# Modulation columns of a two-block transformer: products over transposed weights, reduced on VectorE

## The edit

From piece 4 on, the modulation weights are stored transposed: a half holds 256 output columns, 128 to a partition block, each with all 1024 inputs in a row. The conditioning vector is sent to all 128 partitions by a DMA that repeats it (0.5 MB written, once for each block) and activated there by ScalarE. VectorE takes two 128x1024 tiles per half, multiplies each by the vector, sums along the row and starts the sum with the bias, in one fused instruction that leaves a finished column; the products overwrite the weights in the ring. The matmuls and the separate addition of the bias are gone for pieces 4 to 23. Pieces 0 to 3 are made as before, with their sums moved to the arena.

```diff
+        if j < 4:
+            add(f"ada{j}" + "ab"[x], "ada_w", (512 * x, 512 * x + 512), (512 * j, 512 * j + 512))
+        elif j < 12:
+            add(f"ada{j}" + "ab"[x], "ada_w", None, (512 * j + 256 * x, 512 * j + 256 * x + 256))
...
+        conds = (sz[:, :, :].rearrange("p i n -> p (i n)"), tmp2[:, :])
...
-            def ada(j):            # TensorE
-                yield
-                columns()
-                yield
-                yield
-                cols.append(j)
-                yield
...
+            act.dma_start(conds[0], ins["c"].broadcast_to([128, D])).then_inc(l_c.up(0), 16)
             e.wait_ge(l_vec, 0)
             fn(cact[:, 0:8], vcol("c", 0, 8), ACT.Silu).then_inc(silu_c.up(0))
-            fn(cact[:, 8:16], vcol("c_2", 0, 8), ACT.Silu).then_inc(silu_c.up(1))
+            e.wait_ge(l_c, 0)
+            fn(conds[0], conds[0], ACT.Silu).then_inc(silu_c.up(1))
...
+            act.dma_start(conds[1], ins["c2"].broadcast_to([128, D])).then_inc(l_c.up(1), 16)
             gather()
             for u in range(42):
+                if u == 2:
+                    e.wait_ge(l_c, 1)
+                    fn(conds[1], conds[1], ACT.Silu).then_inc(silu_c.up(2))
...
+            def matvec(j):         # VectorE
+                for x in range(2):
+                    name = ada_name(j) + "ab"[x]
+                    w = raw(name, 2)
+                    for i in range(2):
+                        f = 4 * j + 2 * x + i
+                        e.wait_ge(loaded(name), name)
+                        e.wait_ge(silu_c, 1 + j // 12)
+                        e.wait_ge(l_vec, 0)
+                        dve.tensor_tensor_reduce(w[:, i, :], w[:, i, :], conds[j // 12], 1.0, vcol("ada_b", f), ALU.mult, ALU.add,
+                                                 adaT[:, f:f + 1]).then_inc(ada_d.up((j, 2 * x + i)))
+                        yield
...
-            gln, gad = conv_norm(), chain(*[ada(j) for j in range(4, 10)])
+            gln, gad = conv_norm(), chain(*[matvec(j) for j in range(4, 10)])
...
-            gad = chain(*[ada(j) for j in range(10, 24)])
+            gad = chain(*[matvec(j) for j in range(10, 24)])
```

More of the change, by code:

```diff
@@ L34 @@
 NCONST = 128 * len(CONSTS) + 64 * len(BLOCKS)
-VECS = [("c", 8), ("c_2", 8), ("ada_b", 48), ("ada_b_2", 48), ("norm1_g", 8), ("norm2_g", 8), ("q_norm_g", 3),
+VECS = [("c", 8), ("ada_b", 48), ("ada_b_2", 48), ("norm1_g", 8), ("norm2_g", 8), ("q_norm_g", 3),
         ("kv_norm_g", 2), ("conv_w", 124), ("conv_b", 4), ("conv_ln_g", 4), ("conv_ln_b", 4), ("final_norm_g", 8),
@@ L61, in add, with half @@
         out.append((name, src, rows, cols))
+    def half(j, x):
+        if j < 4:
+            add(f"ada{j}" + "ab"[x], "ada_w", (512 * x, 512 * x + 512), (512 * j, 512 * j + 512))
+        elif j < 12:
+            add(f"ada{j}" + "ab"[x], "ada_w", None, (512 * j + 256 * x, 512 * j + 256 * x + 256))
+        else:
+            c = 512 * (j % 6) + 256 * x
+            add(f"ada2_{j // 6 - 2}_{j % 6}" + "ab"[x], f"ada_w_2.{j // 6 - 2}", None, (c, c + 256))
     def ada(a, b):
@@ L65, in ada @@
             for x in range(2):
[L66 to L71, removed]
+                half(j, x)
     def halves(name, src, c0, c1, rows=D, n=256):
@@ L75, in halves @@
             add(name + x, src, (0, rows), (c, c + n))
-    def half(j, x):
-        add(f"ada{j}" + "ab"[x], "ada_w", (512 * x, 512 * x + 512), (512 * j, 512 * j + 512))
     for x in range(2):
@@ L106, in chunks @@
         while h < 28 and 36 * h <= 26 * u:
[L107 to L112, removed]
+            half(10 + h // 2, h % 2)
             h += 1
@@ L147, in sizes @@
             continue
-        n = sum(b - a for a, b in cols) * ((rows[1] - rows[0]) // 128 if rows else 1)
+        n = sum(b - a for a, b in cols) * ((rows[1] - rows[0] if rows else D) // 128)
         out[name] = (at, n)
@@ L315, in build_program @@
         adaT = sb("adaT", [128, 96])
-        cact = sb("cact", [128, 16])
+        cact = sb("cact", [128, 8])
         modA = sb("modA", [128, 8])
@@ L320, in build_program @@
         small = sb("small", [128, 1024])
-        tmpb = sb("tmpb", [128, 512])
-        tmpc = sb("tmpc", [128, 512])
+        tmp2 = sb("tmp2", [128, 1024])
+        tmpb, tmpc = tmp2[:, 0:512], tmp2[:, 512:1024]
         sqn = sb("sqn", [128, 512])
@@ L359, in build_program @@
             wsl = sb1("wsl", [128, 40])
-        accs = [sz[:, 2 * i:2 * i + 2, :].rearrange("p i n -> p (i n)") for i in range(2)]
+        conds = (sz[:, :, :].rearrange("p i n -> p (i n)"), tmp2[:, :])
         banks = [ctx.enter_context(nc.psum_tensor(f"bank{i}", [128, 512], F32)) for i in range(8)]
@@ L381, in build_program @@
         epsc = vcol("eps")
+        accs = [A[:, 12000 + 512 * i:12512 + 512 * i] for i in range(2)]
         qlat = A[:, 2048:2816].rearrange("p (k t) -> p k t", k=3)
@@ L402, in build_program @@
         apt = [eflat[:, 512 * i:512 * i + 512].rearrange("p (k t) -> p k t", k=2) for i in range(2)]
-        sc3 = halves(tmpb[:, :])
+        sc3 = halves(tmpb)
         cosT = small[64:96, 258:514]
@@ L476, in build_program @@
         l_over = [sig(f"l_over{i}", [f"ov{j}" for j in (i, i + 4)], 16) for i in G4]
+        l_c = sig("l_c", H2, 16)
         l_out = sig("l_out", G4, 16)
@@ L482, in loaded @@
             return l_slot[ORDER.index(name) % NLOAD]
-        silu_c = sig("silu_c", range(2))
+        silu_c = sig("silu_c", range(3))
         rope_d = sig("rope_d", ["pos", "ang"] + [(f, i) for f in "cs" for i in K8] + ["posc", 0, 1])
@@ L490, in build_program @@
         root_a = sig("root_a", [(u, n) for u in range(5) for n in range(4 if u == 2 else 2)])
-        ada_acc = sig("ada_acc", [(j, k) for j in range(2, 24) for k in K8])
+        ada_acc = sig("ada_acc", [(j, k) for j in range(2, 4) for k in K8])
         ada_pe = sig("ada_pe", [(0, "a"), (0, "b"), (1, "a"), (1, "b")])
         ada_row = sig("ada_row", H2)
-        ada_col = sig("ada_col", [0, 2, 3, 1] + list(range(4, 24)))
-        ada_out = sig("ada_out", [0, 2, 3, 1] + list(range(4, 24)))
+        ada_col = sig("ada_col", [0, 2, 3, 1])
+        ada_out = sig("ada_out", [0, 2, 3, 1])
+        ada_d = sig("ada_d", [(j, t) for j in range(4, 24) for t in G4])
         mod_d = sig("mod_d", [(u, i) for u in G4 for i in range((4, 2, 3, 2)[u])])
@@ L650, in freed_by @@
                     return [(ada_pe, (j, name[-1]))]
-                return [(ada_acc, (j, 7 if name[-1] == "b" else 3))]
+                if j < 4:
+                    return [(ada_acc, (j, 7 if name[-1] == "b" else 3))]
+                return [(ada_d, (j, 3 if name[-1] == "b" else 1))]
             if name in SPLIT:
@@ L1342, in norm @@
                     e.wait_ge(cs_a, (g, q, 0))
-                    mm(p[:, :], C("ones"), tmpb[:, :]).then_inc(cs_p.up((g, f"s{q}")))
+                    mm(p[:, :], C("ones"), tmpb).then_inc(cs_p.up((g, f"s{q}")))
                     until(7, (cs_a, (g, q, 1)))
@@ L1537, in tensor_program @@
             each(gx)
-            columns()
-            gln, gad = conv_norm(), chain(*[ada(j) for j in range(4, 10)])
-            weave(tiles4("wo", 0, oT1, [(at_o, 7)]), (gln, 1), (gad, 0.5))
+            gln = conv_norm()
+            weave(tiles4("wo", 0, oT1, [(at_o, 7)]), (gln, 1))
             each(gln)
[L1542 to L1545, removed]
+            each(tiles4("wco", 8, cacc, [(cn_a, ("s", 3))]))
+            each(w_out())
             route()
@@ L1563, in tensor_program @@
                     down(u - 2)
-                for _ in range(matvec_steps(u)):
-                    next(gad, None)
                 if 11 <= u and (u - 11) % 8 < 4:
                     scatter((u - 11) // 8, (u - 11) % 8)
-            warm(1, 1)
-            columns()
-            warm(1, 1)
+            warm(1, 2)
             stat2()
@@ L1823, in high_down @@
                 if u < 2:
-                    e.wait_ge(ada_acc, (9, 7))
+                    e.wait_ge(ada_d, (9, 3))
                 else:
@@ L2012, in norm @@
                     e.wait_ge(cs_p, (g, f"s{q}"))
-                    fn(tmpb[:, :], banks[7][:, :], ACT.Ln, 1.0 / 128, epsc).then_inc(cs_a.up((g, q, 1)))
+                    fn(tmpb, banks[7][:, :], ACT.Ln, 1.0 / 128, epsc).then_inc(cs_a.up((g, q, 1)))
                     e.wait_ge(cs_a, (g, q, 1))
-                    fn(tmpb[:, :], tmpb[:, :], ACT.Exp, -0.5).then_inc(cs_a.up((g, q, 2)))
+                    fn(tmpb, tmpb, ACT.Exp, -0.5).then_inc(cs_a.up((g, q, 2)))
                 def square_out(q):
@@ L2020, in square_out @@
                         e.wait_ge(cs_d, (g, "n0") if q else (g - 1, "n1"))
-                    fn(tmpb[:, :], banks[6][:, :], ACT.Square).then_inc(cs_a.up((g, q, 0)))
+                    fn(tmpb, banks[6][:, :], ACT.Square).then_inc(cs_a.up((g, q, 0)))
                 def high_out(q):
@@ L2307, in ada @@
                     if k == 0:
-                        e.wait_ge(silu_c, 1)
-                        if j >= 4:
```

(27 more changed lines are left out.)

## What the kernel has to compute

```python
# first block: 6 x 1024 columns; the second: 3 x 1024 columns in each of two layers
mod = silu(c) @ ada_w[l] + ada_b[l]
sh1, sc1, gt1, sh2, sc2, gt2 = split(mod, 6)
h = rmsnorm(x, norm1_g[l]) * (1.0 + sc1) + sh1
x = x + gt1 * mixer(h)                    # attention, convolution, gates
h = rmsnorm(x, norm2_g[l]) * (1.0 + sc2) + sh2
x = x + gt2 * hierarchical_moe(h)         # 32 experts

cond = silu(c_2)
for i in range(2):                        # gated delta rule, then forgetting attention
    mod = cond @ ada_w_2[i] + ada_b_2[i]
    shift, scale, gate = split(mod, 3)
    h = rmsnorm_2(x, norm_w_2[i]) * (1 + scale) + shift
    x = x + gate * mixer_2(h)
```

## Baseline

| what | value |
|---|---|
| time, median of 3 runs | 1130.97 us (1127.99 to 1132.86) |
| span of the profiled execution | 1125.3 us |
| TensorE busy | 1045.9 us (93%) |
| VectorE busy | 672.3 us (60%) |
| ScalarE busy | 531.0 us (47%) |
| GpSimd busy | 503.0 us (45%) |
| accumulation on VectorE into `sz`, 128x512 | 154 times, 139.4 us, mean 905 ns |
| idle time of TensorE ended by expert weights | 6.6 us |
| DMA | 186.27 MB, mean 166 GB/s |

### Profiler output for the unedited kernel

One profiled execution on the slowest core, in us unless ns is written; L12 is line 12 of the kernel. 1 busy time (PEld: TensorE's weight loads), 2 busy tenths in 40 slices (PEclk: granted clock), 3 DMA queues, 4 the chain that ended last, 5 costly groups with the idle time before them and its releaser, 6 DMA issues. The chain is left out here.

```text
span 1125.3 us, 20809 instructions
## 1 busy us (share of the span) xinstructions
PE 1045.9 (93%) x8330; PEld 921.9 (82%) x8330; DVE 672.3 (60%) x1425; ACT 531.0 (47%) x1171; POOL 503.0 (45%) x416
## 2 busy tenths in 40 slices
PE   6989989999989899998889999999899988999996
PEld 3787779888878788887788889899788978888885
DVE  5889783865746666676745535725545354555574
ACT  3534445204323322235685757656734544565543
POOL 0652351200535444654784664655442437455441
PEclk9999999999999999999999999999999998999999
DMA  9634325938499999633223222222211223333311
GB/s 366 237 107 189 113 75 204 395 136 337 189 372 346 399 387 390 265 117 139 103 87 114 76 76 77 81 109 79 111 39 39 76 84 125 132 113 117 146 39 38
DMA packets 25873, 186.27 MB, mean 166 GB/s; under 512 B 4145, under 2 KB 4913, under 8 KB 5681
## 3 DMA queue, kind: packets, MB, share of 16 engines
q1 hardware_dynamic: 24192, 184.77, 43.0%
q10 hardware_dynamic: 432, 0.18, 0.1%
q0 software_dynamic: 1152, 0.00, 0.1%
HBM read 196.47 MB, written 1.05 MB: 176 GB/s over the span
## 5 line engine op out<-in xcount | busy, mean ns | idle before, releaser
L3160 POOL TENSOR_TENSOR wL<-ring,wH 128x512 fp32r<-128x512 f32 x210 | 277.1, 1333 | 272.3 <-ACT wH L1614 271.9
L710 PE MATMUL bank<-xH,wH 128*128 128x256 f32 x832 | 257.5, 310 | 10.1 <-DVE xL L2267 3.4
L710 PE MATMUL bank<-xH,wL 128*128 128x256 f32 x832 | 237.0, 285 | 0.0
L710 PE MATMUL bank<-xL,wH 128*128 128x256 f32 x832 | 237.0, 285 | 0.0
L3160 POOL TENSOR_TENSOR wL<-ring,wL 128x512 fp32r<-128x512 f32 x79 | 107.6, 1382 | 172.1 <-ACT wL L1614 172.1
L710 PEld LDWEIGHTS bank<-xH,wH 128*128 128x128 f32 x832 | 160.7, 193 | 26.4 <-issue 12.6
L710 PEld LDWEIGHTS bank<-xH,wL 128*128 128x128 f32 x832 | 161.0, 193 | 5.2 <-issue 4.8
L710 PEld LDWEIGHTS bank<-xL,wH 128*128 128x128 f32 x832 | 160.7, 193 | 0.0
L1614 ACT ACTIVATE wH<-ring 128x512 fp32r<-128x512 f32 x264 | 155.3, 619 | 7.9 <-PE bank L710 5.3
L710 PE MATMUL bank<-ring,xg 128*128 128x256 f32 x640 | 146.0, 382 | 6.7 <-DMA ring<-in_exw 6.6
L2267 DVE SCALAR_TENSOR_TENSOR sz<-ring,cact,sz 128x512 f32<-128x512 f32 x154 | 139.4, 905 | 4.3
(11 more groups left out here) (226 smaller groups left out, 1919.3 us busy)
## 6 DMA issues: line engine op xcount, KB each, us to landing
ring<-in_wts SPq DMA_DIRECT2D x123, 1024.0 KB, 6.0
ring<-in_exw SPq DMA_DIRECT2D x32, 1536.0 KB, 10.4
ring<-in_wts SPq DMA_DIRECT2D x1, 1152.0 KB, 5.2
xT<-in_xT SPq DMA_DIRECT2D x1, 1024.0 KB, 13.4
out<-hT SPq DMA_DIRECT2D x4, 256.0 KB, 2.5
cst<-in_cst SPq DMA_DIRECT2D x1, 800.0 KB, 6.3
ring<-in_wts SPq DMA_DIRECT2D x1, 640.0 KB, 4.2
vec<-in_vec SPq DMA_DIRECT2D x1, 217.5 KB, 5.6
```

What stands on the lines that cost most here:

```text
L710: return pe.matmul(o, l, r, start=start, stop=stop, skip_group_check=True)
L3160: return pool.tensor_tensor(o, x, h.bitcast(F32), ALU.subtract)
```

## Expected

The prediction took TensorE to set the pace where the change acts. Removed matmuls 16.2, less 3.8 returning as waits, less 1.4 for the broadcast, plus 1 for hand-overs, make 12 us: 1119 us, range 1111 to 1128.

## Timing with the edit

The kernel now needs 0.5% less time.

The changed kernel takes 1127.07 us (median of 22 runs, 1122.11 to 1132.03), the kernel before, run beside it, 1132.75 us. The ratio is 0.995, with a 95% interval of 0.9935 to 0.9965: 5.7 us faster, a little under half of the 12 us that were forecast. The profiled executions, 1125.3 and 1121.2 us, are 4.1 us apart.

The account below looks back on a forecast made before the run.

Parts of the forecast that it names:

- The term for what would come back as waits: Expert stage, DMA engines 89 to 102% busy until about 460 us: a third of fourteen groups returns as waits, minus 3.8 us.
- the premise that TensorE sets the pace wherever the change acts: TensorE has little idle time there: busy 18.62 of 20 us from 360 to 380, all 20 from 480 to 500.
- the 6.6 us of direct waits: TensorE's direct waits for expert weights on the whole page, read as a sign that TensorE sets the pace.
- The first stage: Before the experts: six pieces' small matmuls removed from TensorE, about 4.9 us of the 16.2 us.
- The hand-overs: At both stage ends: leaving out the hand-over between TensorE and VectorE should give 1 us.
- The start: At the DMA-bound start: broadcasting the conditioning vector, 0.52 MB at 375 GB/s, costs 1.4 us.
- VectorE: Fused operation on 1024 elements: 1.3 to 1.4 us, eighty times 110 us, against 139 us of accumulation; idle costs nothing among experts.
- The strongest way to a slower kernel: Expert stage: fused operation takes twice the estimate, delays hidden activations, frees weights later; about 1134 us.

## Looking back

### Why the prediction was right in direction and twice too large

The change takes twenty groups of small matmuls, 0.81 us each, off TensorE. It was forecast to save 12 us and saved 5.7 (1127.07 against 1132.75 us, ratio 0.995). The direction and the kinds of terms were right. The term for what would come back as waits was far too small, and the premise that TensorE sets the pace wherever the change acts did not hold among the loads of expert weights.

**The main cause.** Half of what TensorE was spared came back as waits for expert weights. Its idle time ended by those loads grew from 6.6 to 14.7 us, by 8.1 of the 16.1 us taken out. An expert's load is issued when TensorE frees its place in the ring: from 280 to 470 us the queue of loads waited 170.7 us for TensorE and 10.9 us for VectorE. For some experts that leaves only one expert's time, about 5.4 us, until the load is needed: expert 22 starts 7.4 us after the issue of its load in the kernel before and 7.7 us after it in the changed one. A faster TensorE reaches it sooner and stands. With nine of the groups put back there, 7.3 us of work, the changed kernel took only 1.3 us more and the waits fell to 7.3 us. With the loads of experts 14 to 31 cut to a third in both kernels, so that they land in 4.3 us in place of 10, the same change was worth 11.8 us (1122.97 to 1111.22 us).

**The step that failed.** The prediction saw that the DMA engines were 89 to 102% busy until about 460 us and let a third of the fourteen groups in the expert stage, 3.8 us, come back as waits. By the run with nine of these groups put back, about 6.0 of their 7.3 us had come back; by the traces the waits grew by 8.1. The prediction took the 6.6 us of direct waits as a sign that TensorE, and not the loads, set the pace. They were eight waits of at most 1.5 us, spread over the experts, where TensorE already ran at the pace of the loads.

**The clock** had no term. The mean granted clock of TensorE was 0.9818 in the 22 runs of the changed kernel and 0.9840 in 44 runs of the kernel before, taken beside the experiments; within either kernel a run with a clock lower by 0.001 took about 0.8 us longer. From these figures an estimate of 1.7 us of the gain went into lower clock. No run tests this by itself, and what lowers the clock stays open.

**The first stage.** The six groups beside the output projections were put at 4.9 us. The traces show the changed kernel from 1.78 us behind at the first output projection to 2.31 ahead at expert 0, so 4.1 us. That was nearly right.

**The end of the expert stage.** After expert 29 the changed kernel goes from 0.52 us ahead to 4.16 at expert 39. There the DMA engines are 0.23 busy (480 to 500 us), TensorE is full, and its saving stays: 3.6 us for four groups.

**The hand-overs** between TensorE and VectorE at the ends of the two stages were put at 1 us and gave nothing to speak of. At the end of the expert stage the lead is 4.16 us at the last expert and 4.15 us at the first matmul of the next norm: the 0.81 us taken out there were followed by a new wait of 0.64 us for VectorE.

**The start** was put at 1.4 us for the broadcast of the conditioning vector. ScalarE's first work on the tokens, which are loaded behind it, began at 18.18 us in place of 16.91, so 1.3 us later, but TensorE's summing of the first columns came only 0.76 us later. ScalarE stood 9.27 us for the broadcast itself; the tokens, which it needs next, landed only 0.26 us after that work, so this wait cost nothing of its own.

**VectorE** was forecast well: 1.28 us for 1024 elements, against an estimate of 1.3 to 1.4 us, and its busy time fell by 39.6 us. From 290 to 465 us TensorE waited 14.7 us for expert weights, 1.4 us for ScalarE and never for VectorE, as forecast. The strongest way to a slower kernel, a fused operation at twice its price, did not come about.

Put together, as an estimate from these figures: 2.2 to 4.3 us more than allowed for came back as waits, the output projections gave 0.8 less, the hand-overs and the last group 1.8 less, the four groups ahead of it 0.4 more, the start cost 0.6 less, and the clock took 1.7. The 12 us become 4.4 to 6.5; 5.7 were measured.

How much of a load's time is its own bytes and how much is other loads on the same engines the runs don't settle: a cut of 15.75 MB in the modulation halves changed the waits from 14.7 to 12.0 us only, but those loads became rows of 2 KB and left the DMA engines 0.85 busy; the cut of the expert loads to a third made the loads shorter and the DMA engines less busy at once (0.76, from 360 to 380 us). The Trainium skill's page "DMA: Bandwidth & Descriptors", section "Specifications", gives 435 GB/s as the ceiling of the fabric over which a core's DMA engines write to SBUF; this case's trace stays under it, with 360 to 418 GB/s in the 20 us stretches from 340 to 460 us. A ring in which expert weights are issued one expert earlier was not tried.

### What to carry to other kernels

Before counting work taken off the busiest engine as gained, look for what that engine's own progress releases: if a load is issued when it frees a buffer, and lands only just in time, its saving turns into a wait. Short and frequent waits on one kind of load, here eight of about a microsecond, can mean that the engine already runs at the pace of the loads there, not that there is room. Put a price on a removed group by the place where it stands: the same 0.81 us was worth all of it in a stretch with idle DMA engines (3.6 us for four groups) and about a sixth among the loads (1.3 us for nine). And where two kernels are a few microseconds apart, compare the granted clock of their runs as well.

### What the runs showed of the hardware that was not expected

VectorE's fused product and reduction took 1.28 us for 128x1024 elements, but nine of the eighty took longer than 1.32: eight 1.63 to 1.74 us, and one 2.36. All nine overlapped elementwise work of GpSimd (timelines of VectorE and GpSimd, changed kernel, 211 to 214 us):

```profile
211.12 1.64 DVE L2318 CUSTOM_DVE_ANT_0 ring<-ring,sz,vec 128x1024 f32<-128x1024 f32 x1
212.70 0.08 DVE L2318 DVE_READ_ACCUMULATOR2_ANT adaT<- 128x1 f32 x1
212.70 1.73 DVE L2318 CUSTOM_DVE_ANT_0 ring<-ring,sz,vec 128x1024 f32<-128x1024 f32 x1
...
210.96 2.39 POOL L3356 TENSOR_TENSOR arena<-arena 128x256 f32<-128x256 f32 x2 [28.00 <-DVE arena L2255]
```

GpSimd at work is not enough for it. Among the experts a fused operation kept its 1.28 us beside another product of GpSimd; what makes the difference no run shows:

```profile
384.34 1.28 DVE L2318 CUSTOM_DVE_ANT_0 ring<-ring,tmp,vec 128x1024 f32<-128x1024 f32 x1
...
384.62 2.14 POOL L3159 TENSOR_TENSOR wL<-ring,wL 128x512 fp32r<-128x512 f32 x1 [5.22 <-ACT wL L1599]
```

TensorE's clock fell to its lower level, 1.2 of 2.4 GHz, for short spells at other places than in the kernel before; two of them, from the stretches of the changed kernel:

```profile
286.00:288.00 2.00, 1.79 (x5) 1.52 (x6) 1.38 (x4) 1.28 (x4) 0.40 (x1) 0.50 0.04 8
...
518.00:520.00 2.00, 2.00 (x8) 1.75 (x7) 0.00 (x0) 0.82 (x3) 1.23 (x2) 0.50 0.00 0
```

Ahead of the first TensorE had done twenty matmuls of 8 columns and stood for 0.75 us; the matmuls of the next expert took 4.86 us in place of 3.62. It isn't the change alone that does it: the same spell shows in the kernel before with the loads of experts 14 to 31 cut (6.89 us from expert 2 to 3, against 5.40), and not in the changed kernel with that cut (5.40).

Cutting a load's bytes to a quarter brought it in only a little sooner: among the experts the modulation halves of 1024 KB landed 8.0 us after their issue (median, changed kernel), and cut to 256 KB, in rows of 2 KB, after 6.5.
